# First stage of a hybrid gated-branch layer: tokens loaded first, modulation in four column groups of TensorE, projection begun on half of k

## The diff under test

The token tiles of x are loaded ahead of all weights. The first columns of shift and of scale (k blocks 0 to 3) go to two buffers of their own (`early`), followed by half of k of the first `w_in` load, the context tokens, and the other shift and scale columns through ring slots 0 and 1. Each token tile is normalised and turned as it comes, put unmodulated into `hT` or `hcT`, and modulated there in place, k block by k block, once its scale and shift exist. A modulation load is multiplied with 32 columns of conditioning (two used, the others zero), k steps spread over the four 32-partition output groups, two rounds; a matmul with a selection matrix of two columns then turns each 128-column piece and sums the four groups. The first six projection groups accumulate k blocks 0 to 3 in six banks of their own before the second half of the modulation is there, and take k blocks 4 to 7 later. Left out below are declarations, a move of two small tiles to another ring slot, and small changes of waits.

```diff
@@ -50,8 +50,7 @@
 
 
 
-LOADS = ([("mod", c) for c in range(4)]
-         + [("in", 3), ("in", 2), ("in", 4), ("in", 0), ("in", 1)]
+LOADS = ([("mod", 1), ("mod", 3), ("in", 3), ("in", 2), ("in", 4), ("in", 0), ("in", 1)]
          + [("gate", 3, 0), ("gate", 3, 1), ("gate", 1, 0), ("gate", 1, 1)]
          + [("gate", 0, 0), ("gate", 0, 1), ("gate", 2, 0), ("gate", 2, 1), ("out", 0), ("out", 1)])
 N_LOADS = len(LOADS)
...
@@ -173,6 +174,7 @@
         osb = region(R1 + 3072, 4, HD)
         osq = region(R1 + 3328, 4, HD)
 
+        early = [region(R_G + 3072 + a * KD * CW, KD, CW) for a in range(2)]
         mrow = region(R_YT, 4, CW)
         modw = region(R_QK, KD, CW)
         macc = region(R1 + 3072, 2, CW)
...
@@ -291,6 +294,11 @@
 
         gates = gate_steps()
         MODS = 8
+        FIRST_MODS = [0, 2, 1, 3]
+
+        def proj_bank(g):
+
+            return groups[g][3] if g < NT else 6 + g % 2
 
         def mod_acc(m):
 
@@ -363,15 +371,19 @@
             sp.dma_start(rows[64:72, :], rowview(A["norm1_g"][0])).then_inc(rows_in, 16)
             sp.dma_start(rows[72:80, :], rowview(A["norm2_g"][0])).then_inc(rows_in, 16)
             sp.dma_start(tab[:, 0:P], A["table"][:, 0:P]).then_inc(rows_in, 16)
-            for n in range(3):
-                load(n)
-            sp.dma_start(tab[:, P:], A["table"][:, P:]).then_inc(table_in, 16)
             xs = A["x"][0].rearrange("(t p) d -> t p d", p=P)
             cs = A["ctx"][0].rearrange("(t p) d -> t p d", p=P)
-            for t in range(NT):
-                sp.dma_start(xin[:, t], xs[t] if t < XT else cs[t - XT]).then_inc(x_in[t], 16)
-                if t == 1:
-                    load(3)
+            for t in range(XT):
+                sp.dma_start(xin[:, t], xs[t]).then_inc(x_in[t], 16)
+            for a in range(2):
+                sp.dma_start(early[a], mw[:, :, 2 * a * CW:(2 * a + 1) * CW]).then_inc(early_in[a], 16)
+            sp.dma_start(ring[:, 2, 0:4, :], wi[:, 0:4, 3 * CW:4 * CW]).then_inc(first_half_in, 16)
+            for t in range(XT, NT):
+                sp.dma_start(xin[:, t], cs[t - XT]).then_inc(x_in[t], 16)
+            load(0)
+            load(1)
+            sp.dma_start(ring[:, 2, 4:KD, :], wi[:, 4:KD, 3 * CW:4 * CW]).then_inc(ring_in[2], 16)
+            sp.dma_start(tab[:, P:], A["table"][:, P:]).then_inc(table_in, 16)
             sp.dma_start(rope[:, :, :, :], A["rope"].rearrange("(t p) f -> p t f", p=P)
                          .rearrange("p t (a f) -> p t a f", a=2)).then_inc(small_in, 16)
...
@@ -380,13 +392,12 @@
             sp.dma_start(sink[:, :], A["sink_c"].partition_broadcast(P).rearrange("q a d -> q (a d)")).then_inc(small_in, 16)
             sp.dma_start(rbias[:, :], A["router_b"].partition_broadcast(P)).then_inc(small_in, 16)
             sp.dma_start(rw[:, :, :], A["router_w"].rearrange("(k p) e -> p k e", p=P)).then_inc(small_in, 16)
-            for n in range(4, 6):
+            for n in range(3, 5):
                 load(n)
-            sp.wait_ge(xT_done, KD)
-            sp.wait_ge(cT_done, KD)
+            sp.wait_ge(xT_done, NT)
             sp.dma_start(lb, A["hgrn_lb_logits"].partition_broadcast(P).rearrange("q a b d -> q (a b d)")).then_inc(small_in, 16)
             second_gate = LOADS.index(("gate", 3, 1))
-            for n in range(6, second_gate):
+            for n in range(5, second_gate):
                 load(n)
             sp.wait_ge(yG_ready, XT)
             sp.dma_start(dftL, A["dft_long"].rearrange("c (s p) t -> p c s t", p=P)).then_inc(dft_in, 16)
@@ -470,19 +481,52 @@
             turn(ps[:, 0, 0:80], rows[0:80, :], 80).then_inc(rowsT, 1)
 
 
+            def turn_x(t):
+
+                pe.wait_ge(xn_done, t + 1)
+                if t in (2, 3, 5):
+                    pe.wait_ge(raw_act, t - 1 if t < XT else t)
+                    pe.wait_ge(raw_dve, t - 1 if t < XT else t)
+                first = 4 if t >= XT else 2 * (t % 2)
+                for k in range(KD):
+                    last = turn(ps[:, first + k // 4, (k % 4) * P:(k % 4 + 1) * P], xin[:, t, k * P:(k + 1) * P])
+                last.then_inc(xT_done, 1)
+
+            def first_mod(i):
+
+                if i < 2:
+                    pe.wait_ge(early_in[i], 16)
+                    w = early[i]
+                else:
+                    pe.wait_ge(ring_in[i - 2], ring_value(i - 2))
+                    w = ring[:, i - 2, 0:KD, :]
+                if i >= 1:
+                    pe.wait_ge(mrow_ready, i)
+                for half in range(2):
+                    for q in range(4):
+                        last = mm(ps[32 * q:32 * q + 32, 6, :], condw[:, 4 * half + q, :], w[:, 4 * half + q, :], half == 0, half == 1)
+                last.then_inc(mrow_mm, 1)
+                if i >= 2:
+                    pe.wait_ge(mrow_mm, i + 1)
+                    nc.tensor.sem_inc(ring_used[i - 2], 1)
+
+            def turn_mod(i):
+
+                pe.wait_ge(mrow_ready, i + 1)
+                if i == 2:
+                    pe.wait_ge(a1_ready, 1)
+                for j in range(4):
+                    ct = 4 * FIRST_MODS[i] + j
+                    last = mm(ps[:, 7, 2 * ct:2 * ct + 2], mrow[:, i, j * P:(j + 1) * P], pick2[:, :], True, True)
+                last.then_inc(mrowT, 1)
+
             pe.wait_ge(cond_ready, 1)
-            for n in range(4):
-                pe.wait_ge(ring_in[n % RING], ring_value(n))
-                for k in range(KD):
-                    last = mm(ps[0:2, 4 + n, :], cond[:, k, :], ring[:, n % RING, k, :], k == 0, k == KD - 1)
-                last.then_inc(mrow_mm, 1)
-                pe.wait_ge(mrow_mm, n + 1)
-                nc.tensor.sem_inc(ring_used[n % RING], 1)
-            for ct in range(16):
-                if ct % 4 == 0:
-                    pe.wait_ge(mrow_ready, ct // 4 + 1)
-                last = turn(ps[:, 1, 2 * ct:2 * ct + 2], mrow[0:2, ct // 4, (ct % 4) * P:(ct % 4 + 1) * P], 2)
-            last.then_inc(mrowT, 1)
+            for t in range(XT):
+                turn_x(t)
+            first_mod(0)
+            turn_mod(0)
+            first_mod(1)
+            turn_mod(1)
 
             def mod_sum(m):
 
...
@@ -492,31 +536,38 @@
                 last.then_inc(macc_mm, 1)
 
 
-            for k in range(KD):
-                if k == 0:
-                    pe.wait_ge(xn_done, NT)
-                if k >= 2:
-                    pe.wait_ge(hT_x, k - 1)
-                for t in range(XT):
-                    last = turn(ps[:, 2 + k % 2, t * P:(t + 1) * P], xin[:, t, k * P:(k + 1) * P])
-                last.then_inc(xT_done, 1)
-                if k >= 2:
-                    pe.wait_ge(hT_c, k - 1)
-                for t in range(CT):
-                    last = turn(ps[:, 4 + k % 2, t * P:(t + 1) * P], xin[:, XT + t, k * P:(k + 1) * P])
-                last.then_inc(cT_done, 1)
-
+            def proj_first(g):
+
+                n, c, kind, t = groups[g]
+                if g == 2:
+                    pe.wait_ge(first_half_in, 16)
+                if g == 0:
+                    pe.wait_ge(raw_act, NT)
+                    pe.wait_ge(raw_dve, NT)
+                for k in range(4):
+                    if g == 2:
+                        pe.wait_ge(hT_x, k + 1)
+                    if g == 0:
+                        pe.wait_ge(hT_c, k + 1)
+                    rows_of = hcT[:, k, (t - XT) * P:(t - XT + 1) * P] if t >= XT else hT[:, k, t * P:(t + 1) * P]
+                    mm(ps[:, proj_bank(g), :], rows_of, ring[:, n % RING, k, :], k == 0, False)
 
             def proj(g):
                 n, c, kind, t = groups[g]
                 slot = n % RING
                 pe.wait_ge(ring_in[slot], ring_value(n))
-                if g >= 2:
+                if g in (6, 7):
+                    pe.wait_ge(a1_ready, 2)
+                if g >= 8:
                     pe.wait_ge(pj_done, g - 1)
-                bank = 6 + g % 2
+                bank = proj_bank(g)
                 lo, hi = {0: (256, 512), 2: (0, 256), 4: (0, 256)}.get(c, (0, 512)) if t >= XT else {1: (256, 512)}.get(c, (0, 512))
-                for k in range(KD):
+                for k in range(4 if g < NT else 0, KD):
                     w = ring[:, slot, k, :]
+                    if g == 0:
+                        pe.wait_ge(hT_c, k + 1)
+                    if g == 2:
+                        pe.wait_ge(hT_x, k + 1)
                     if kind == "feat":
                         last = mm(ps[:, bank, :], w[:, t * P:(t + 1) * P], hT[:, k, :], k == 0, k == KD - 1)
                     elif t >= XT:
@@ -639,11 +690,21 @@
                     last = turn(ps[:, bank, t * P:(t + 1) * P], yG[:, t, ft * P:(ft + 1) * P])
                 last.then_inc(yT_mm, 1)
 
-            pe.wait_ge(hT_x, KD)
-            pe.wait_ge(hT_c, KD)
-            pe.wait_ge(table_in, 16)
+            proj_first(2)
+            proj_first(3)
+            turn_x(4)
+            proj_first(4)
+            turn_x(5)
```

(140 more changed lines are left out.)

## What the kernel has to compute

```python
def reference(...):
    cond = jax.nn.silu(c)[:, None, :]
    cond_ctx = jax.nn.silu(c_ctx)[None, None, :]
    m = jnp.split(cond @ mod_w[l] + mod_b[l], MOD_CHUNKS, axis=-1)       # 6 chunks of 1024
    mc = jnp.split(cond_ctx @ mod_w[l] + mod_b[l], MOD_CHUNKS, axis=-1)
    h = modulate(rms_norm(x, norm1_g[l]), m[0], m[1])                    # h * (1 + scale) + shift
    hc = modulate(rms_norm(xc, norm1_g[l]), mc[0], mc[1])
    y, y_x = mixing_sublayer(h, hc, w_in[l], ...)                        # starts with h @ w_in, hc @ w_in
    x = x + m[2] * y
    h = modulate(rms_norm(x, norm2_g[l]), m[3], m[4])
    x = x + m[5] * moe_ffn(h, router_w, router_b, moe_w1[l], moe_w3[l], moe_w2[l])
```

## Where the time went without the edit

| | |
|---|---|
| time, median of 3 runs | 977.68 us (974.68 to 979.91) |
| the profiled execution: its own time | 976.92 us |
| its span in the profile | 975.1 us |
| TensorE matmul busy (PE) | 901.2 us, 92% of the span |
| TensorE weight load busy (PEld, overlaps PE) | 467.6 us, 48% |
| VectorE (DVE) busy | 393.6 us, 40% |
| ScalarE (ACT) busy | 197.0 us, 20% |
| GpSimd (POOL) busy | 127.1 us, 13% |
| share of PE in the chain that ended last | 90% |
| mean granted TensorE clock | 0.961 |

### Its profile

One profiled execution on the slowest core, in us unless ns is written; L12 is line 12 of the kernel. 1 busy time (PEld: TensorE's weight loads), 2 busy tenths in 40 slices (PEclk: granted clock), 3 DMA queues, 4 the chain that ended last, 5 costly groups with the idle time before them and its releaser, 6 DMA issues.

```text
span 975.1 us, 9229 instructions
## 1 busy us (share of the span) xinstructions
PE 901.2 (92%) x3507; PEld 467.6 (48%) x3507; DVE 393.6 (40%) x801; ACT 197.0 (20%) x430; POOL 127.1 (13%) x110
## 2 busy tenths in 40 slices
PE   5999999899989999999999999999994899999970
PEld 1345466544854444555555554544453444444430
DVE  0366255632334522655566671101236522222224
ACT  0510256100000103323223330110120221211110
POOL 0000000331007700001111111111000010000003
PEclk9999999999979999999999999999995899999995
DMA  8932020300008303416252618113123589999817
GB/s 320 354 118 70 17 87 1 108 0 1 1 6 297 109 0 126 141 58 194 87 194 87 194 44 302 34 53 129 44 80 130 179 300 367 372 366 364 319 67 259
DMA packets 80860, 145.74 MB, mean 149 GB/s; under 512 B 5344, under 2 KB 38320, under 8 KB 80816
## 3 DMA queue, kind: packets, MB, share of 16 engines
q1 hardware_dynamic: 75056, 124.18, 37.1%
q0 software_dynamic: 3456, 12.58, 3.5%
q10 hardware_dynamic: 2304, 8.39, 2.1%
HBM read 132.55 MB, written 12.58 MB: 149 GB/s over the span
## 4 chain that ended last, share of the span: by engine, by line
PE 90%; DVE 4%; DMA 3%; ACT 1%; issue 1%; POOL 1%; POOLq 0%; SPq 0%; DVEq 0%; ACTq 0%
PE ps L463 84%; PE ps L466 6%; DMA arena<-ye,slot_of 1%; DMA arena<-in_mod_w 1%; DVE arena L1206 1%; ACT arena L933 1%; POOL arena L1679 0%; DMA arena<-xd,tok_of 0%; DMA ye<-arena 0%; DVE arena L1264 0%; DVE arena L1514 0%; DVE arena L1216 0%; ACT arena L927 0%; DVE arena L1205 0%; POOLq L101 0%
## 5 line engine op out<-in xcount | busy, mean ns | idle before, releaser
L463 PE MATMUL ps<-arena 128*128 128x512 f32 (+8 forms) x2622 | 779.7, 480 | 19.3 <-DVE arena L1453 5.7
L463 PEld LDWEIGHTS ps<-arena 128*128 128x128 f32 (+3 forms) x2622 | 366.7, 175 | 388.0 <-issue 363.7
L933 ACT ACTIVATE arena<-ps 128x128 f32<-128x128 f32 (+2 forms) x133 | 56.1, 445 | 210.0 <-PE ps L463 144.7
L466 PEld LDWEIGHTS ps<-tab,arena 128*128 128x128 f32 (+1 forms) x492 | 57.3, 145 | 36.1 <-issue 29.1
L466 PE MATMUL ps<-tab,arena 128*128 128x128 f32 (+1 forms) x492 | 66.5, 277 | 8.0 <-DMA arena<-xd,tok_of 3.3
L1318 DVE SCALAR_TENSOR_TENSOR arena<-arena,ps 128x512 f32<-128x512 f32 x32 | 22.0, 687 | 122.9 <-ACT arena L1023 122.7
L1650 POOL TENSOR_TENSOR arena<-arena 128x512 f32<-128x512 f32 x24 | 30.4, 1267 | 279.8 <-DVE arena L1318 279.8
L1023 ACT ACTIVATE arena<-ps 128x512 f32<-128x512 f32 x32 | 19.1, 598 | 198.7 <-PE ps L463 198.7
L1553 DVE TENSOR_TENSOR arena<-arena,ps 128x256 f32<-128x256 f32 x16 | 6.7, 421 | 96.3 <-ACT arena L1130 96.3
L1603 POOL TENSOR_TENSOR stat<-stat,mhalf 128x12 f32<-128x12 f32 (+3 forms) x17 | 22.0, 1296 | 173.3 <-DVE stat L1161 173.1
L1619 POOL TENSOR_TENSOR arena<-arena,tab 128x1024 f32<-128x1024 f32 x12 | 22.7, 1910 | 163.9 <-PE ps L466 140.9
(11 more groups left out here) (151 smaller groups left out, 415.2 us busy)
## 6 DMA issues: line engine op xcount, KB each, us to landing
arena<-in_moe_w SPq DMA_DIRECT2D x32, 1024.0 KB, 9.9
arena<-in_w_in SPq DMA_DIRECT2D x13, 2048.0 KB, 10.2
arena<-in_mod_w SPq DMA_DIRECT2D x16, 1024.0 KB, 5.3
arena<-in_moe_w SPq DMA_DIRECT2D x32, 512.0 KB, 10.5
arena<-in_mod_w SPq DMA_DIRECT2D x4, 2048.0 KB, 12.0
ye<-arena ACTq DMA_DIRECT2D x16, 512.0 KB, 7.4
arena<-in_w_out SPq DMA_DIRECT2D x2, 2048.0 KB, 9.0
arena<-in_x SPq DMA_DIRECT2D x4, 512.0 KB, 12.2
```

The costliest lines, as they stand in the source:

```text
L463: return nc.tensor.matmul(o, l, r, start=start, stop=stop, skip_group_check=True)
L466: return nc.tensor.transpose(o, i, ident[0:n, 0:n])
L933: return A_(o, i, ACT.Copy)
```

## Measured

Change in run time: -1.1%.

The kernel after the change takes 966.15 us in the median of 4 runs (964.70 to 966.96), beside 976.69 us for the kernel before in the same comparison (4 runs, 974.68 to 979.91): a ratio of 0.9887, 95% interval 0.9856 to 0.9918. A second comparison on another occasion gave 965.81 us and a ratio of 0.9888 (0.9861 to 0.9915). The profiled execution took 965.91 us, its span is 964.0 us, 11.1 us less than the 975.1 us of before.

A forecast was written before the change was run, and what follows sets the result against it. TensorE sets the pace, DMA the start: 29 + 41.4 + 2.2 + 6 + 2 = 80.6 us against 91.5 us, a gain of 11 us; 977.7 - 11 = 966.7 us, range 960.5 to 973.5.

The forecast's parts named there:

- the strongest way to the other side: On TensorE the four groups run one after another, 7 us per load; projection from 36 us, kernel 983 us; slower 0.06.
- The start: First stage: DMA sets when the projection begins, near 29 us in place of 50.02 us.
- The rate behind the forecast: DMA at 354 GB/s brings 2.1 MB of x and two early 2.1 MB loads by about 22.5 us.
- 6.5 us up to the projection: After the early loads: first modulation products, copy, turn, scale and shift, and first in-place block add about 6.5 us.
- a load's products: Modulation matmuls on TensorE with four groups: an estimated 1.8 us per load in place of 7.03 us.
- the context turns: Turning of context tokens on TensorE after the projection has started: 2.2 us.
- two loads inside the projection: Two modulation loads on TensorE after the projection has started, with exposed copies: 3 us each, 6 us in all.
- slow first matmuls: First matmuls on TensorE after the projection starts: 2 us extra.
- 41.4 us for the groups: The six projection groups of the first load on TensorE take the same 41.4 us as before.
- the end of the first load's groups: Point compared in the first stage: 80.6 us against 91.5 us before, a gain of 11 us.
- The gain reaches the end: Later stages hang on each other, not on an absolute time, so the 11 us gain reaches the kernel's end.
- the six sigmoids: VectorE gets them closer together, but projections of the next two loads give it time to catch up.

## Afterwards

### Why the prediction was right

The forecast was 966.7 us within 960.5 to 973.5, a gain of 11 us; the kernel takes 966.15 us, against 976.69 us before, a gain of 10.5 us. The mechanism was right, and one term of the sum was clearly too small; that the total came out within 0.6 us is in part luck, as the terms below show.

**Main cause.** The modulation products no longer stand in line on TensorE. Before, each of four loads took 7.03 us or more, and the projection waited for all four and for the turned tokens until 50.02 us. After, eight matmuls spread over four groups of 32 output partitions take 1.92 us. With only this undone (the same matmuls, all into one group) a load took 7.05 us, the second load's groups started at 98.95 us instead of 80.01, and the kernel took 984.3 us, 0.7% more than before the change and not 1.1% less. The size fits: four loads of 5.13 us more each, less 1.73 us that TensorE had spent waiting for the DMA, are 18.8 us, and 98.95 - 80.01 = 18.9 us. The time rose by 18.2 us. It is also the case that the forecast named as the strongest way to the other side, at 983 us, with the start at 36 us (it came at 35.95). The Trainium skill, "TensorE: Matmul & The Clock Gate", Part 3, states that matmuls on different column groups run at the same time, and gives 2.38 times for three groups. The trace agrees that they overlap, and four groups here gave 7.05 / 1.92 = 3.7 times.

**The groups pay only with the new order.** Put alone on the kernel before, they made it 0.5% slower (980.9 us), since the DMA and the last token tile then set the start: the last modulation load came at 31.6 us, its rows were copied at 38.1 us behind the squares of the tokens, and the turning of the modulation, 32 instructions of two columns with full weights, cost 6.99 us where small transposes had taken 1.1 us. That turning and the 48 transposes of the tokens behind it (8.54 us, before 6.1) ran for the most part on a granted clock of 0.50. With TensorE's waits filled by extra matmuls the clock stayed up until the turning had begun, but the kernel still took 980.5 us. In the changed kernel the first modulation half is loaded right behind the tokens and turned by 26.2 us, and the turning costs 1.05 us per load. So neither half of the change is worth anything alone: the order without the overlap +0.7%, the overlap without the order +0.5%, both together -1.1%.

**The start.** The forecast had the DMA set it, with the second of the early modulation loads there at 22.5 us. It was: TensorE waited 1.73 us for that load and multiplied it at 22.45 us. The rate behind the forecast, 354 GB/s, was read from 24 us that contain a slow stretch (157 and 171 GB/s from 36 to 40 us). After the change the rate was 392 GB/s from 8.0 to 22.4 us, but 7.1 MB had moved by then and not only the 6.3 MB that were counted, so that the arrival came out right partly by luck. From there the forecast allowed 6.5 us up to the projection, with the first products perhaps on the lower clock; it took 4.9 us, as they ran on a granted clock of 1.00. In another execution of the same kernel the clock stood at 0.50 there, the products took 3.22 us and the projection began at 28.30 us.

**The early start on half of k.** The forecast let the projection begin about 29 us in; it began at 27.36 us. With the projection held back until all of the modulation was turned, it began at 43.55 us, the second load's groups started at 85.3 us, and the kernel took 968.6 us (969.1 us in a second comparison). The early start is worth 5.3 us or more in the first stage and 2.5 to 3.9 us in the time, so it is a part of the gain and not the whole of it.

**The terms of the sum.** Forecast: 1.8 us for a load's products, 2.2 us for the context turns, 3 us for each of two loads inside the projection with their copies and turns, 2 us for slow first matmuls, 41.4 us for the groups, in sum 80.6 us for the end of the first load's groups. Measured: 1.92 us; 0.88 us for each turned tile, 1.8 in all; 48.26 - 44.71 = 3.55 us for a load, the one term that was clearly too small, since the turning matmul costs 1.05 us; 8.80 us for 16 instructions that take 6.9 at full clock, 1.9 us; and 80.01 us. The start came 1.6 us earlier than forecast and the two loads cost 1.1 us more, so that the errors nearly cancel, which is luck. From one groups' start to the next the first stage gave 91.76 - 80.01 = 11.75 us, not 11; the span kept 11.1 us, since the last stretch behind the experts was 0.8 us longer in this trace, and nothing in the forecast had foreseen either.

The lower clock was forecast as a cost of 2 us, and cost 1.9. What brings it about is not settled here, but it is not idleness alone. In these windows (length, busy of PE, PEld, DVE, ACT, POOL, granted clock, DMA share, GB/s) of the kernel after, TensorE's clock falls to 0.50 (1.2 GHz) where the projection begins:

```profile
24.00:26.00 2.00, 1.28 (x12) 0.91 (x8) 0.00 (x0) 0.60 (x1) 0.00 (x0) 1.00 1.02 404
26.00:28.00 2.00, 0.79 (x3) 0.36 (x3) 1.74 (x6) 1.43 (x3) 0.00 (x0) 0.92 1.04 388
28.00:30.00 2.00, 2.00 (x4) 0.94 (x3) 1.34 (x5) 0.87 (x2) 0.55 (x1) 0.50 1.06 389
30.00:32.00 2.00, 2.00 (x4) 0.77 (x4) 0.87 (x3) 0.00 (x0) 0.55 (x1) 0.72 1.07 389
```

With all products in one group TensorE was far busier ahead of the projection, and those first matmuls took the same 8.80 us. In both kernels what stands directly ahead is a copy (0.7 us idle), the turning (1.05 us) and the wait for VectorE (1.2 us). With the projection held back behind all of the modulation, the copy and the turning stood ahead of it but no such wait, and the granted clock stayed at 1.00.

**The gain reaches the end.** The later stages hang on each other: the lead was 11.75 us at the second load and 11.88 us at the last expert. The forecast set aside the worry that VectorE falls behind with the six sigmoids, and rightly. Its reciprocals run back to back until 92.4 us, but TensorE is then busy with the next two loads and waits for it nowhere; up to the first log sums at 114.9 us the idle times are 0.3 us.

### What to carry to other kernels

When a matmul has few weight columns and a long k, put its k steps into different groups of 32 output partitions and sum the groups with one thin matmul, that is, one with few moving columns. Before that, find out what sets the end once the engine is free: here the freed time was worth 11 us only because the loads were put in the order in which the work needs them, and it was lost where they were not. Price what the trick adds (the turning matmul, the exposed copy and the lower clock behind them) from the same trace.

### What the runs showed of the hardware

- A thin matmul with full weights is dear for its size: at a granted clock of 1.00, 8 instructions with 128 x 128 weights and two columns took 1.05 us, 0.13 us each, as much as one of the 128-column transposes (48 in 6.1 us). With weights of only 32 rows and 128 columns the 8 took 1.05 us as well. 32 such instructions took 4.65 us, the last of them on a falling clock, where 16 transposes of 2 x 128 took 1.1 us. With the gaps in front filled, the weight loads were busy for all of the 1.7 us from 40.3 to 42.0 us, where this turning begins. This points to the weight loads, and not the moving columns, as what sets its pace.
- A busy engine can still lose its clock. With the four groups alone and extra matmuls in the gaps, TensorE was busy for 2.00 of 2.00 us in each window from 36 to 52 us, and the granted clock fell from 1.00 at 40 to 42 us to 0.50 at 44 to 46 us. The Trainium skill, "TensorE: Matmul & The Clock Gate", Part 4, says that the full clock does not engage for transposes, as a transpose "doesn't count as PE-busy the same way". The traces here do not bear this out: the clock fell at 42.9 us, during the two-column turning and before the first transpose at 44.80 us, and it was back at 1.00 by 50 us, when TensorE had done nothing but transposes for 5 us. In the kernel before, the 48 transposes stand behind 30 us of modulation matmuls and 1.1 us of small transposes, and the clock stays at 1.00 through all of them. What it is in the two-column stretch that brings the fall is not shown.
- The router's last 32 matmuls took 6.85 us in some executions and 3.9 us in others of the same kernel (the kernel after shows both, the first on a granted clock of 0.50 and the second on 0.87 to 0.98), which is 3 us of scatter that no change of the first stage makes.
